# A two-layer hybrid decoder step: output projection in Strassen form, and the first two chunk decays issued before the value projection ends

### Which function is being tuned?

```python
def layer_forward(x, lw, nsa_fn, conv_buf, h0, s0):
    ...
    o, s_new = gla_recurrent(q, k, v, log_g.reshape(B, T, GLA_HEADS, GLA_DK), s0)
    o_b = rms_norm(o, lw['gla_norm']).reshape(B, T, GLA_HEADS * GLA_DV).astype(x.dtype) * jax.nn.silu(g_r)
    ...
    merged = (m_a * (o_a @ lw['w_rg_out']) + m_b * (o_b @ lw['w_gla_out'])
              + m_c * (o_c @ lw['w_nsa_out']))
    x = x + merged @ lw['w_out']
    h = rms_norm(x, lw['norm_ffn'])
    x = x + (jax.nn.silu(h @ lw['w_ffn_gate']) * (h @ lw['w_ffn_up'])) @ lw['w_ffn_down']
    return x, (cmp_kv, slc_kv, win_state, s_new.astype(x.dtype), h_last.astype(x.dtype), conv_new)
```

### Which lines change?

The output projection becomes four more Strassen steps between the merge and the FFN. Each takes 7 products of 4 matmuls for two tiles, and adds its results to the residual with the eleven sums that the down projection uses. The input sums T1 to T4 are made from the merged tiles, T1 during the last but one merge step, half of the others in the last one and half after it; TensorE runs the first P1 ahead of the wait for the last merged tile. The squares of two tiles are taken per step. The `ffn` roots are spread into another pair of PSUM banks, as the numbering of the banks moves on.

In GLA, ScalarE makes `EG`, `EB` and the first two decays after the sixth of the ten `gv` evacuations instead of after the tenth, and VectorE's wait for `EB` moves from before the first `diff` to where `EB` is read.

```diff
-    t += [(("wo", i), "dve") for i in range(KT)]
+    t += [(("wo", hf, i), "sums") for hf in range(2) for i in range(2)]
...
+    WO_STEPS = [("wo", hf, i) for hf in range(2) for i in range(2)]
...
-    STEPS = MERGE_STEPS + FFN_STEPS + DOWN_STEPS
+    STEPS = MERGE_STEPS + WO_STEPS + FFN_STEPS + DOWN_STEPS
+    N_WO, N_FFN = len(MERGE_STEPS), len(MERGE_STEPS) + len(WO_STEPS)
     NTH = {key: q for q, key in enumerate(STEPS)}
-    SETS = ["hm", "oa", "ob", "oc", "hf", "f0", "f8", "f16"]
+    SETS = ["hm", "oa", "ob", "oc", "wo", "hf", "f0", "f8", "f16"]
...
+    MADE_MERGED = {"T1": 1, "T3": 5, "T2": 6, "T4": 7}
...
-        return ADDED if STEPS[q][0] == "fd" else STORED
+        return ADDED if STEPS[q][0] in ("fd", "wo") else STORED
...
+    def input_made(name, t):
+
+        at = SETS.index(name)
+        before = 4 * at + (MADE_MERGED["T4"] - 4 if at > SETS.index("wo") else 0)
+        return sem("st_inputs"), before + (MADE_MERGED if name == "wo" else MADE_X)[t]
+
     def input_sums(dve, name, inputs):
 
         x, xsum = inputs[name]
-        n, done = 4 * SETS.index(name), sem("st_inputs")
+        n, done = input_made(name, "T3")[1] - 1, sem("st_inputs")
         dve.tensor_tensor(xsum["T3"], input_block(x, "B22"), input_block(x, "B12"), ALU.subtract).then_inc(done, 1)
         dve.wait_ge(done, n + MADE_X["T3"])
         dve.tensor_tensor(xsum["T1"], input_block(x, "B12"), input_block(x, "B11"), ALU.subtract).then_inc(done, 1)
@@ -510,6 +523,26 @@
         dve.tensor_tensor(xsum["T2"], input_block(x, "B22"), xsum["T1"], ALU.subtract).then_inc(done, 1)
         dve.wait_ge(done, n + MADE_X["T2"])
         dve.tensor_tensor(xsum["T4"], xsum["T2"], input_block(x, "B21"), ALU.subtract).then_inc(done, 1)
+
+    def merged_first(dve, inputs):
+
+        x, xsum = inputs["wo"]
+        dve.tensor_tensor(xsum["T1"], input_block(x, "B12"), input_block(x, "B11"), ALU.subtract
+                          ).then_inc(sem("st_inputs"), 1)
+
+    def merged_second(dve, i, inputs):
+
+        x, xsum = inputs["wo"]
+        done, n = input_made("wo", "T1")
+        ks = slice(2 * i, 2 * i + 2)
+        dve.wait_ge(done, n)
+        dve.tensor_tensor(xsum["T3"][:, ks, :], input_block(x, "B22")[:, ks, :], input_block(x, "B12")[:, ks, :],
+                          ALU.subtract).then_inc(done, 1)
+        dve.tensor_tensor(xsum["T2"][:, ks, :], input_block(x, "B22")[:, ks, :], xsum["T1"][:, ks, :],
+                          ALU.subtract).then_inc(done, 1)
+        dve.wait_ge(done, n + 3 * i + 2)
+        dve.tensor_tensor(xsum["T4"][:, ks, :], xsum["T2"][:, ks, :], input_block(x, "B21")[:, ks, :],
+                          ALU.subtract).then_inc(done, 1)
...
+    ROOT_PAIR = {"mix": 2, "ffn": 0}
...
+        EARLY = 2
...
+                def decay(u):
+                    act.wait_ge(sem("gl_d"), u + 1)
+                    act.activation(W[u % 2], W[u % 2], ACT.Exp).then_inc(sem("gl_w"), 1)
...
-                act.wait_ge(sem("gl_scan"), 1)
-                own.tick(act.activation(EG, GB[:, :, T:TA], ACT.Exp))
-                act.activation(EB, GB[:, :, P - 1:T:P], ACT.Exp).then_inc(sem("gl_eb"), 1)
+                        if i == 1 and tt == 0:
+                            act.wait_ge(sem("gl_scan"), 1)
+                            own.tick(act.activation(EG, GB[:, :, T:TA], ACT.Exp))
+                            act.activation(EB, GB[:, :, P - 1:T:P], ACT.Exp).then_inc(sem("gl_eb"), 1)
+                            for u in range(EARLY):
+                                decay(u)
...
-                        act.wait_ge(sem("gl_d"), u + 1)
-                        act.activation(W[u % 2], W[u % 2], ACT.Exp).then_inc(sem("gl_w"), 1)
+                        if u >= EARLY:
+                            decay(u)
...
-                dve.wait_ge(sem("gl_eb"), 1)
...
                     own(dve.tensor_copy(ST[:, 0, :], bank[2][:, 0:DV]))
+                    dve.wait_ge(sem("gl_eb"), 1)
                     for c_ in range(1, NT):
...
+        oa4, ob4 = Space(flat(oaT)), Space(flat(obT)[:, 3 * 4 * HA:])
+        inputs["wo"] = MG, {t: oa4.take(4, HA) for t in ("T1", "T3", "T2", "T4")}
+        MKEPT = [ob4.take(HA) for _ in range(3)]
+        hm4 = Space(arena[:, KT * TA:])
+        tag_sq["ffn"] = [hm4.take(TA) for _ in range(2)]
+        ms8 = hm4.take(TA)
...
-                pe.wait_ge(sem("proj_read_dve"), dve_reads(MERGE_STEPS[-1]))
-                for hf in range(2):
-                    w = open_slab(pe, f"wo{hf}")
-                    for m in range(4):
-                        j = 4 * hf + m
-                        proj_T(pe, ("wo", j), lambda k: w[:, k, m * P:(m + 1) * P], MG)
+                pe.wait_ge(sem("proj_read_dve"), dve_reads(("mo", 0, 2, 1)))
+                for q in range(N_WO, N_FFN):
+                    open_slab(pe, step_slab(q))
+                    product(pe, q, "P1", wsum, inputs)
+                    pe.wait_ge(sem("proj_read_dve"), dve_reads(MERGE_STEPS[-1]))
+                    for prod in ORDER[1:]:
+                        product(pe, q, prod, wsum, inputs)
                 norm_pe(pe, "ffn", ms8)
...
-                for k in range(KT):
-                    act.wait_ge(sem("proj_read_dve"), dve_reads(("wo", k)))
-                    square_tile(act, "ffn", k)
+                for q in range(N_WO, N_FFN):
+                    act.wait_ge(*sums_done(q - 1, "U2" if q > N_WO else "C21"))
+                    keep_first(act, q, MKEPT[0])
+                    if q > N_WO:
+                        act.wait_ge(*sums_done(q - 1, "C21"))
+                        for k in range(2):
+                            square_tile(act, "ffn", 2 * (q - 1 - N_WO) + k)
+                act.wait_ge(*sums_done(N_FFN - 1, "C21"))
+                for k in range(2):
+                    square_tile(act, "ffn", KT - 2 + k)
...
-                    if 1 <= q < len(MERGE_STEPS) - 1:
+                    if q >= 1:
                         weight_sums(dve, q + 1, wsum)
+                    if q == N_WO - 2:
+                        dve.wait_ge(sem("proj_read_dve"), dve_reads(("mo", 0, 2, 1)))
+                        merged_first(dve, inputs)
+                    if q == N_WO - 1:
+                        dve.wait_ge(sem("proj_read_dve"), dve_reads(("mo", 1, 2, 0)))
+                        merged_second(dve, 0, inputs)
...
-                for j in range(KT):
-                    wait_proj(dve, ("wo", j))
-                    dve.tensor_tensor(two(xT[:, j, :]), both(proj_pair(("wo", j))), two(xT[:, j, :]), ALU.add
-                                      ).then_inc(sem("proj_read_dve"), 1)
-                    if j >= 2:
-                        add_square(dve, "ffn", j - 1, ms8)
-                add_square(dve, "ffn", KT - 1, ms8)
+                dve.wait_ge(sem("proj_read_dve"), dve_reads(MERGE_STEPS[-1]))
+                merged_second(dve, 1, inputs)
+                for q in range(N_WO, N_FFN):
+                    if q + 1 < N_FFN:
+                        weight_sums(dve, q + 1, wsum)
+                    j = 2 * (q - N_WO)
+                    added_sums(dve, q, xT[:, j:j + 2, :], *MKEPT)
+                    if j == 2:
+                        add_square(dve, "ffn", 1, ms8)
+                    if j > 2:
+                        for k in range(j - 2, j):
+                            add_square(dve, "ffn", k, ms8)
+                for k in range(KT - 2, KT):
+                    add_square(dve, "ffn", k, ms8)
```

More of the change, by code:

```diff
@@ L301, in slab_used @@
             key = (n, 0)
+        elif n == "wo":
+            key = (n, int(d), 1)
         elif n == "fd":
@@ L433, in step_slab @@
         n, *k = STEPS[q]
+        if n == "wo":
+            return f"wo{k[0]}"
         return f"{n}{k[0] // 2}" if n in ("fg", "fu") else f"{n}{k[0]}{k[1]}"
@@ L437, in set_of @@
         n, *k = STEPS[q]
-        return {"mg": "hm", "fg": "hf", "fu": "hf"}.get(n) or (("oa", "ob", "oc")[k[1]] if n == "mo" else f"f{k[1]}")
+        return {"mg": "hm", "fg": "hf", "fu": "hf", "wo": "wo"}.get(n) or (("oa", "ob", "oc")[k[1]] if n == "mo" else f"f{k[1]}")
     def half_tiles(q):
@@ L476, in product @@
         if b[0] == "T":
-            pe.wait_ge(sem("st_inputs"), 4 * SETS.index(set_of(q)) + MADE_X[b])
+            pe.wait_ge(*input_made(set_of(q), b))
             b = xsum[b]
@@ L638, in spread_roots_pe @@
         for tt, n in TOKENS:
-            last = pe.matmul(bank[4 + tt // NT][:, tt % NT * P:tt % NT * P + n], rstd[0:n, 1, tt:tt + 1].to_broadcast([n, P]),
+            last = pe.matmul(bank[ROOT_PAIR[tag] * 2 + tt // NT][:, tt % NT * P:tt % NT * P + n], rstd[0:n, 1, tt:tt + 1].to_broadcast([n, P]),
                              ident[0:n, 0:n], start=True, stop=True)
@@ L681, in norm_dve @@
         dve.wait_ge(*normed(tag, "sum", KT + 1))
-        both_banks = pair[2].rearrange("p a n -> p (a n)")[:, 0:TA]
+        both_banks = pair[ROOT_PAIR[tag]].rearrange("p a n -> p (a n)")[:, 0:TA]
         for k in range(KT):
@@ L2627, in build @@
```

(10 more changed lines are left out.)

### Where does the old version spend its time?

One profiled execution on the slowest core, in us unless ns is written; L12 is line 12 of the kernel. 1 busy time (PEld: TensorE's weight loads), 2 busy tenths in 40 slices (PEclk: granted clock), 3 DMA queues, 4 the chain that ended last, 5 costly groups with the idle time before them and its releaser, 6 DMA issues. The chain is left out here.

```text
span 3674.8 us, 46680 instructions
## 1 busy us (share of the span) xinstructions
PE 3424.9 (93%) x17688; PEld 2647.5 (72%) x17688; DVE 1851.1 (50%) x3941; ACT 780.1 (21%) x1594; POOL 327.4 (9%) x440
## 2 busy tenths in 40 slices
PE   6999899989879999999979998999898899999999
PEld 5876756655558887888868676566555688878887
DVE  4714634557445544555566156245663455345555
ACT  2322322146300001000033133221562000000000
POOL 0000011024510000000000000210344000000000
PEclk9999998979989999999989999989798999999999
DMA  4121183220532331222132112822206422222131
GB/s 151 34 87 48 51 234 110 77 107 1 184 126 92 92 92 46 92 81 98 41 107 75 69 49 79 223 69 81 104 1 195 147 83 75 86 69 92 58 120 41
DMA packets 217821, 337.08 MB, mean 92 GB/s; under 512 B 56486, under 2 KB 116626, under 8 KB 212858
## 3 DMA queue, kind: packets, MB, share of 16 engines
q1 hardware_dynamic: 198010, 276.27, 23.4%
q0 software_dynamic: 10176, 48.77, 4.0%
q10 hardware_dynamic: 9408, 8.98, 0.7%
HBM read 313.63 MB, written 37.10 MB: 95 GB/s over the span
## 5 line engine op out<-in xcount | busy, mean ns | idle before, releaser
L375 PE MATMUL pair<-hT,ring 128*128 128x260 f32 (+1 forms) x2112 | 486.9, 392 | 7.8 <-ACT obT L1159 5.9
L375 PEld LDWEIGHTS pair<-hT,ring 128*128 128x128 f32 (+1 forms) x2112 | 410.1, 195 | 78.8 <-issue 9.7
L527 DVE TENSOR_TENSOR arena<-arena,pair 128x260 f32<-128x260 f32 x490 | 188.9, 422 | 407.2 <-PE pair L485 406.1
L390 PE MATMUL pair<-ring,hT 128*128 128x512 f32 x640 | 278.7, 593 | 1.0 <-PEq L1403 1.0
L485 PE MATMUL pair<-hT,ring 128*128 128x260 f32 x1088 | 257.9, 391 | 6.3 <-DVE hT L684 3.4
L485 PE MATMUL pair<-hT,arena 128*128 128x260 f32 x1088 | 260.8, 383 | 1.2 <-DVE hT L508 1.2
L485 PE MATMUL pair<-oaT,arena 128*128 128x260 f32 x1056 | 253.6, 382 | 0.0
L485 PEld LDWEIGHTS pair<-hT,ring 128*128 128x128 f32 x1088 | 211.0, 195 | 41.7 <-issue 5.3
L485 PEld LDWEIGHTS pair<-hT,arena 128*128 128x128 f32 x1088 | 206.5, 190 | 33.7 <-issue 2.0
L390 PEld LDWEIGHTS pair<-ring,hT 128*128 128x128 f32 x640 | 120.3, 190 | 146.2 <-issue 145.8
L485 PEld LDWEIGHTS pair<-oaT,arena 128*128 128x128 f32 x1056 | 200.6, 190 | 30.8
(11 more groups left out here) (420 smaller groups left out, 5189.2 us busy)
## 6 DMA issues: line engine op xcount, KB each, us to landing
ring<-in_w_in_dram SPq DMA_DIRECT2D x38, 2048.0 KB, 8.2
ring<-in_w_ffn_gate_dram SPq DMA_DIRECT2D x10, 2048.0 KB, 7.9
ring<-in_w_ffn_up_dram SPq DMA_DIRECT2D x10, 2048.0 KB, 8.3
ring<-in_w_ffn_down_dram SPq DMA_DIRECT2D x8, 2048.0 KB, 7.8
out_s_win_kv_dram<-in_cache_win_kv_dram SPq DMA_DIRECT2D x2, 8176.0 KB
ring<-in_state_gla_dram SPq DMA_DIRECT2D x8, 1024.0 KB
out_s_gla_dram<-ring SPq DMA_DIRECT2D x16, 512.0 KB
ring<-in_w_in_dram SPq DMA_DIRECT2D x64, 128.0 KB, 3.5
```

The source lines that it names most:

```text
L375: last = pe.matmul(pair[o][0:m, half, 0:HA], lhs(k), rhs[:, k, half * HA:(half + 1) * HA], start=(k == 0), stop=(k == nk - 1))
L390: last = pe.matmul(big[0:rows, 0:w], hT[:, k, tt * P:tt * P + rows], slab[:, k, 0:w], start=(k == 0), stop=(k == KT - 1))
L527: dve.tensor_tensor(dst, a, step_bank(q, prod), op).then_inc(sem("st_sums"), 1)
```

### How long did it take before?

| what | value |
|---|---|
| median of 3 runs | 3673.8 us (3671.69 to 3677.97) |
| profiled execution, its own time | 3676.79 us |
| span of the trace | 3674.8 us |
| granted TensorE clock, mean | 0.955 of full speed |
| TensorE busy | 3424.9 us (93%) |
| VectorE busy | 1851.1 us (50%) |
| ScalarE busy | 780.1 us (21%) |
| GpSimd busy | 327.4 us (9%) |

### What was predicted before the run?

TensorE was taken to bound the kernel at both places, its idle time there being waits for VectorE. 2 x (7.7 + 4.6) = 24.6 us, plus 2 us for the slow first tile, gave 3648 us, likely between 3641 and 3656.

### What happened to the run time?

The kernel now needs 0.96% less time.

The kernel after takes 3637.7 us (median of 4 runs, 3634.31 to 3645.15) against 3673.44 us before: a ratio of 0.9904, 95% interval 0.9892 to 0.9917, so 35.7 us less. The profiled execution took 3634.31 us; its trace spans 3632.3 us. It is the fastest of its four runs, and the profiled one of before (3676.79 us) is among the slowest of its own, so the two traces lie 42.5 us apart, more than the medians do.

A forecast was written before the change was run, and what follows sets the result against it.

The forecast's parts named there:

- early decays: Ahead of the scores: scaled keys made during the value projection, scores start sooner than 318.17 us, 4.6 us a layer off.
- The projection's matmuls: Output projection: Strassen's steps need 112 matmuls in place of 128, which takes 7.0 us off.
- the pause ahead of the projection: Wait for the last merged tile, 3.07 us: partly filled by the first P1, so 1.8 us more goes.
- The slow start of the projection: Output projection's slow first tile cost 2 us; a shorter pause sparing half gives 2 us over both layers.
- The longer end: End of the output projection: four additions of squares in a row, wait 3.3 us instead of 2.20, 1.1 us lost.
- VectorE as the way to end slower: Output projection: eleven result sums ahead of weight sums delay each of eight steps by 4 us, 3681 us; chance of slower 0.02.

The follow-up runs named there:

- second comparison: The kernel after, unchanged, run once more against the kernel before: 3641.54 us (4 runs), ratio 0.9919 (0.9900 to 0.9938).

### Why was the prediction right in kind and too small in size?

The change makes the kernel 35.7 us faster (3673.44 to 3637.7 us, ratio 0.9904, interval 0.9892 to 0.9917; in a second comparison 31.8 us, 0.9919, interval 0.9900 to 0.9938). The main cause is shown: in two stretches of each layer TensorE works less and waits less, 6.2 to 6.4 us in front of the scores and 8.3 us from the merge to the FFN, 29.2 us over both layers, and the two stretches repeat to 0.01 us between two traces of the new kernel. Made alone, the early decays took 13.9 us off and the Strassen projection 14.2, together 28.1. A faster kernel was forecast, at 3648 us and between 3641 and 3656 (its terms, 26.6 us off 3673.8, give 3647.2); the time lies 3.3 us below the range, in the second comparison, at 3641.54 us, just inside it.

- *The early decays were mis-sized: 4.6 us a layer forecast, 6.2 and 6.4 measured.* This is the term that failed, by 3.4 us over both layers. Only the earlier start was counted: the first scores of the gated linear attention begin after a pause of TensorE of 1.23 us instead of 5.84, which is the 4.6. But with the long pause the granted clock fell, to a mean of 0.76 over the 6.9 us that follow, and the first four score matmuls took 2.05 us; with the short one the clock stays at 1.00 and they take 1.16. With twelve matmuls that nothing reads put into the old pause, and the scores as late as before, the stretch lost 1.58 and 1.82 us: that is the missing part. The slow 2.05 us stood in the profile before, and the forecast gave them no price.
- *The projection's matmuls: 16 of 128 fewer, 7.0 us a layer forecast, and held.* From the last product of the merge to the projection's end it took 61.13 us and now takes 50.67. The 10.46 us split into 7.0 for the 16 matmuls, 1.76 for the pause ahead of the projection (3.07 to 1.31 us, where 1.8 was forecast) and 1.7 for the clock, which had been at a mean of 0.80 at its start and is now 1.00.
- *The slow start of the projection: half of its 2 us a layer was forecast to go; the slow spell went whole.* It is worth 1.7 us: an identical copy of the old kernel lacked it in one layer and was 1.68 us shorter there. In the six cases with a pause of 1.3 us (three traces in which TensorE runs P1, the first of a step's seven products, ahead of the wait for the last merged tile, two layers each) no spell of low clock followed. With P1 put behind that wait the pause was 3.3 us again, the spell was back in both layers, and the stretch took 3.6 us more, half for the order and half for the clock.
- *The longer end: 1.1 us a layer forecast, 2.15 measured.* TensorE's wait for the last additions of squares grew by 1.34 us (2.20 to 3.54), and behind the longer pause the matmuls of the norm's sums ran at a granted clock of 0.50 where it had been 1.00: 1.99 us instead of 1.18, so that the FFN is reached another 0.81 us late. The chain of four additions was seen, the clock again not. The 0.81 us came in both layers of both traces of the new kernel, but it is not fixed: with the new projection alone the same pause cost 0.00 us behind it in one layer and 1.66 in the other. Over both layers this takes back 2.1 us, more than the 1.4 that the point before gave; the projection as a whole came to 16.6 us, where 17.4 were forecast.
- *VectorE as the way to end slower:* the forecast's rival was that VectorE's eleven sums of results come ahead of the next step's weight sums and hold up each of the eight steps by 4 us. That did not happen: TensorE ran from the third product to the end of the projection without a pause, 45.60 of 45.60 us in either layer.
- *The range:* the two stretches alone, 29.2 us, would give 3644.2 us, inside it; so the mis-sized term by itself does not explain the miss. The remaining 6.5 us of the first comparison, 2.6 of the second, lie outside them, in stages whose instructions are unchanged. Two traces of the unchanged old kernel differ by 3.5 us there, two of the new by 3.9, and the new kernel's runs spread over 12.6 us (3634.31 to 3646.91). So the remainder can be scatter in large part, for which the range left no room beside an error of size. Whether a part of it lasts stays open: the first comparison's interval (30.5 to 39.7 us) just leaves 29.2 out, the second's (22.8 to 36.7) holds it, and in the second layer, between the first transposed keys of the gated linear attention and the merge, the four traces with early decays are 3.1 to 6.8 us shorter than the first one of the old kernel, three further traces without them 0.4 to 3.0.

The Trainium skill, page "TensorE: Matmul & The Clock Gate", section "Part 1: The HAM clock gate", states that the array's clock has two levels, 1.2 and 2.4 GHz, and falls to the lower one when the engine has been idle. The traces agree: the same four score matmuls take 2.05 us behind 5.84 us of idle time and 1.13 us when that time is filled with other matmuls. The same section states that the number of slow matmuls varies from run to run for the same kernel. The traces agree here too: an identical copy of the old kernel had the slow start of the projection in one layer of two, the first trace in both.

### What carries over to other kernels?

Price a pause of TensorE by what follows it as well: compare the same matmul's time right behind the pause with its steady time, and add the difference when the change shortens the pause, or when it lengthens one. A step of independent work moved ahead of a wait (one product of four matmuls here, 1.75 us) was worth its own length and, where it kept the clock up, as much again: 1.8 and 1.8 us. Read a stage's gain from the starts of the same instructions in both traces, with a second trace of the unchanged kernel beside them: it tells a gain that repeats to 0.01 us from stages that wander by 3 us on their own.

### What was unexpected of the hardware?

At the two places of the change a pause of 1.3 us left the granted clock at 1.00 six times in six ahead of the projection, one of 3.1 to 3.3 us there was followed by a spell of low clock seven times in ten, and one of 5.84 us ahead of the scores six times in six. Identical work behind an identical pause still differed: the 64 small matmuls of the second layer's attention took 3.89 us in three traces and 6.1 to 6.3 us in five, each time behind 1.27 or 1.28 us of idle time.
